# Attention values made transposed, two heads in column tiles, with 1/sum folded into the turning of the probabilities

### What does this kernel compute?

```python
# branch A: 3 groups x 4 head slots, head size 64; s = q k^T / 8 + bias, causal, window and dilation of the group
p = exp(s - max(s)); den = sum(p); o_g = (p @ v_g) / den
o_a[slot] = sum over g of softmax_g(max + log(den)) * o_g      # 4 slots x 64
# branch B: 8 heads; s = q k^T / 8 + cq - ck (cumulated log forget gates), causal
o_b[head] = softmax(s) @ v                                      # 8 heads x 64
merged = sigmoid(g_A) * (o_a @ w_branch_a) + sigmoid(g_B) * (o_b @ w_branch_b)
x = x + merged @ w_out
x = x + routed_ffn(rmsnorm(x))      # 32 experts, 12.6 MB of weights each
```

### What does the change do?

The probabilities are no longer turned by a transpose. VectorE makes, for each head of a pair, a diagonal matrix that holds 1/sum (`diag`, from `anti`, the identity in reversed order), and the turning is a product of the probabilities with it, which scales at the same time. The product with the values has the values as stationary matrix (64 wide) and the turned probabilities moving, and the two heads of a pair write the two halves of a bank's partitions, in turns (`blocks` has the head innermost). What comes out is `oT` itself; ScalarE copies it out pair by pair. The batches of scaling (`attn_out`) and the turning of the outputs go. `probsT` has three buffers instead of four. `oT` moves to `reg_n`, `mT` to `reg_t` and `junk` to `reg_r`, with a wait for `bgu_ok` before the first write of `junk`.

```diff
--- before.py
+++ after.py
@@ -100,7 +100,7 @@
 def blocks(p):
 
     kind, t, _ = PAIRS[p]
-    return [(i, g, k) for i in range(2) for g in range(GROUPS if kind == "a" else 1) for k in range(t + 1)]
+    return [(i, g, k) for g in range(GROUPS if kind == "a" else 1) for k in range(t + 1) for i in range(2)]
 
 
 
@@ -109,6 +109,7 @@
 PER_GB = 3 * KB
 FILLS = NGB * PER_GB
 LATE = 24
+NPT = 3
 HI_AT = {11: (1, 2)}
 LO_AT = {10: (0, 1), 11: (3, 4)}
 
@@ -197,8 +198,7 @@
 
         h = reg_n[:, :].rearrange("p (t d) -> p t d", t=TT)
         oflat = reg_n[:, :]
-        o_a = oflat[:, 0:TT * SLOTHEADS * HD].rearrange("p (t d) -> p t d", t=TT)
-        o_b = oflat[:, TT * SLOTHEADS * HD:TT * (SLOTHEADS * HD + FW)].rearrange("p (t d) -> p t d", t=TT)
+        oT = oflat[:, 0:6 * SEQ].rearrange("p (k s) -> p k s", k=6)
         hn_hi = reg_n_r[:, :].rearrange("p (t d) -> p t d", t=TT)
         hn_lo = hT_hi_f[:, :].rearrange("p (t d) -> p t d", t=TT)
 
@@ -216,8 +216,8 @@
         qk = reg_a[:, :].rearrange("p (t d) -> p t d", t=TT)
         sq = reg_b[:, 2048:2048 + TT * BANK].rearrange("p (t d) -> p t d", t=TT)
         qkT = reg_b[:, :].rearrange("p (k s) -> p k s", k=QKW // P)
-        mT = reg_n[:, :].rearrange("p (k s) -> p k s", k=KB)
-        junk = reg_t[:, :].rearrange("p (t d) -> p t d", t=TT)
+        mT = reg_t[:, :].rearrange("p (k s) -> p k s", k=KB)
+        junk = reg_r[:, D + BANK:2 * D]
         bgu = reg_r_r[:, 0:D]
         bgu_raw = reg_r[:, D:2 * D]
         bdown = reg_r[:, 2 * D:3 * D]
@@ -232,7 +232,6 @@
 
         vflat = vflat_t[:, :]
         hw = TT * TOPK * NE
-        oT = vflat[:, 0:6 * SEQ].rearrange("p (k s) -> p k s", k=6)
         x1T = vflat[:, 512:512 + KB * SEQ].rearrange("p (k s) -> p k s", k=KB)
         hit = reg_r[:, D:D + hw].rearrange("p (t k e) -> p t k e", t=TT, k=TOPK)
         ghit = reg_r[:, D + hw:D + 2 * hw].rearrange("p (t k e) -> p t k e", t=TT, k=TOPK)
@@ -248,7 +247,8 @@
             return reg_a[:, at[0] - n:at[0]]
 
         probs = [take(2 * GROUPS * SEQ).rearrange("p (i c) -> p i c", i=2) for _ in range(2)]
-        probsT = [take(BANK) for _ in range(4)]
+        probsT = [take(BANK) for _ in range(NPT)]
+        diag = [take(2 * P).rearrange("p (i c) -> p i c", i=2) for _ in range(2)]
 
         GW = GROUP * SLOTS
         xT = [reg[:, SLOT:SLOT + 4 * GW].rearrange("p (k s) -> p k s", k=4) for reg in (reg_a, reg_b)]
@@ -341,8 +341,8 @@
             "fstep", "fexp", "fln", "logf_ok", "cum_ps", "cum_ok"))
         ck_ok = sem("ck_ok")
         sc_ps, sc_add, mx, nmx, pr_ok = (sem(n) for n in ("sc_ps", "sc_add", "mx", "nmx", "pr_ok"))
-        pT_ps, pT_ok, pv, rden_ok, o_ok = (sem(n) for n in ("pT_ps", "pT_ok", "pv", "rden_ok", "o_ok"))
-        oT_ps, oT_act, oT_dve, br_ps, br_mul = (sem(n) for n in ("oT_ps", "oT_act", "oT_dve", "br_ps", "br_mul"))
+        pT_ps, pT_ok, pv, rden_ok, diag_ok = (sem(n) for n in ("pT_ps", "pT_ok", "pv", "rden_ok", "diag_ok"))
+        oT_ok, br_ps, br_mul = (sem(n) for n in ("oT_ok", "br_ps", "br_mul"))
         mT_ok, wo_ps, x1_ok = sem("mT_ok"), sem("wo_ps"), sem("x1_ok")
         sq2, norm2, std2, hn_ok, x1T_ps, x1T_act, x1T_dve = (sem(n) for n in (
             "sq2", "norm2", "std2", "hn_ok", "x1T_ps", "x1T_act", "x1T_dve"))
@@ -465,7 +465,7 @@
             in_chunk_read(sp, NIN - 1)
             for c in range(2):
                 expert_load(sp, 0, c, False)
-            sp.wait_ge(oT_ps, 2)
+            sp.wait_ge(sc_ps, NPAIR)
             expert_load(sp, 1, 0, True)
 
             sp.wait_ge(gate_ps, NGB // 2)
@@ -698,17 +698,20 @@
                             round_chunk(c, slice(half * KB // 2, (half + 1) * KB // 2))
                 if what == "turn":
                     act.wait_ge(pT_ps, n + 1)
-                    if n >= 4:
-                        act.wait_ge(pv, n - 3)
+                    if n >= NPT:
+                        act.wait_ge(pv, n - NPT + 1)
                     w = len(PIECES[n][1]) * P
-                    act.activation(probsT[n % 4][:, 0:w], bank(4)[:, 0:w], ACT.Copy).then_inc(pT_ok, 1)
+                    act.activation(probsT[n % NPT][:, 0:w], bank(4)[:, 0:w], ACT.Copy).then_inc(pT_ok, 1)
+                if what == "values" and (n + 1 == len(PIECES) or PIECES[n + 1][0] > PIECES[n][0]):
+                    p = PIECES[n][0]
+                    kind, t, s0 = PAIRS[p]
+                    act.wait_ge(pv, n + 1)
+                    act.activation(oT[:, s0 // 2 + (0 if kind == "a" else 2), t * P:(t + 1) * P],
+                                   bank(6 + p % 2)[:, 0:P], ACT.Copy).then_inc(oT_ok, 1)
                 if what == "fill" and n % (2 * PER_GB) == 2 * PER_GB - 1:
                     if n // (2 * PER_GB):
                         gates_out(n // (2 * PER_GB))
 
-            act.wait_ge(oT_ps, 1)
-            act.activation(oT[:, :, 0:P], ps[0][:, 0:6 * P].rearrange("p (k s) -> p k s", k=6),
-                           ACT.Copy).then_inc(oT_act, 1)
             gates_out(NGB // 2 - 1)
             act.wait_ge(gate_raw, NGB // 2)
             for j in range(KB):
@@ -722,11 +725,14 @@
                                   ebias_in, 16)
             act.dma_start(bdown[0:NE, :], a["b_down"][0]).then_inc(ebias_in, 16)
 
+            act.wait_ge(bgu_ok, 1)
             for i in range(2 * TT):
                 t, n = i // 2, i % 2
                 act.wait_ge(x1_ok, i + 1)
+                if i:
+                    act.wait_ge(sq2, i)
                 hs = slice(n * BANK, (n + 1) * BANK)
-                act.activation(junk[:, t, hs], xres[:, t, hs], ACT.Square,
+                act.activation(junk, xres[:, t, hs], ACT.Square,
                                accum_out=ssq[:, t, n:n + 1]).then_inc(sq2, 1)
                 if n == 0:
                     act.wait_ge(x1T_ps, i + 1)
@@ -905,20 +911,22 @@
 
             dve.wait_ge(consts, 13)
 
-            def attn_out(n, u0, u1, src, dst):
-
-                dve.wait_ge(pr_ok, u1)
-                dve.reciprocal(rden[:, u0:u1], den[:, u0:u1]).then_inc(rden_ok, 1)
-                dve.wait_ge(rden_ok, n)
-                dve.wait_ge(pv, 1 + max(i for i, (p, _) in enumerate(PIECES) if 2 * p < u1))
-                dve.tensor_tensor(dst.rearrange("p (u d) -> p u d", d=HD), src.rearrange("p (u d) -> p u d", d=HD),
-                                  rden[:, u0:u1].unsqueeze(2).to_broadcast([P, u1 - u0, HD]), ALU.mult).then_inc(o_ok, 1)
+            def weights(p):
+
+                dve.wait_ge(pr_ok, 2 * p + 2)
+                dve.reciprocal(rden[:, 2 * p:2 * p + 2], den[:, 2 * p:2 * p + 2]).then_inc(rden_ok, 1)
+                dve.wait_ge(rden_ok, p + 1)
+                for i in range(2):
+                    dve.tensor_scalar(diag[p % 2][:, i, :], anti[:, :], rden[:, 2 * p + i:2 * p + i + 1], None,
+                                      ALU.mult).then_inc(diag_ok, 1)
 
             for what, p in ATTENTION:
                 if what != "scores":
                     continue
                 kind, t, s0 = PAIRS[p]
                 nk = keys(p)
+                if p:
+                    weights(p - 1)
                 dve.wait_ge(sc_ps, p + 1)
                 if p >= 2:
                     dve.wait_ge(pT_ps, 1 + max(i for i, (v, _) in enumerate(PIECES) if v == p - 2))
@@ -954,14 +962,7 @@
                     if p in LO_AT[c]:
                         half = LO_AT[c].index(p)
                         rest_of_chunk(c, slice(half * KB // 2, (half + 1) * KB // 2))
-                if p == NPA + 1:
-                    attn_out(1, 0, NUA, bank(6), o_a.rearrange("p t d -> p (t d)"))
-                if p == NPA + FH // 2 + 1:
-                    attn_out(2, NUA, NUA + FH, bank(7), o_b[:, 0, :])
-            attn_out(3, NUA + FH, NU, bank(6), o_b[:, 1, :])
-
-            dve.wait_ge(oT_ps, 2)
-            dve.tensor_copy(oT[:, :, P:SEQ], ps[1][:, 0:6 * P].rearrange("p (k s) -> p k s", k=6)).then_inc(oT_dve, 1)
+            weights(NPAIR - 1)
 
             for j in range(KB):
                 dve.wait_ge(br_ps, j + 1)
@@ -1295,26 +1296,25 @@
             def turn(n):
 
                 p, bs = PIECES[n]
-                pe.wait_ge(pr_ok, 2 * p + 2)
+                pe.wait_ge(diag_ok, 2 * p + 2)
                 if n:
                     pe.wait_ge(pT_ok, n)
                 for m, (i, g, k) in enumerate(bs):
                     o = g * keys(p) + k * P
-                    last = pe.transpose(bank(4)[:, m * P:(m + 1) * P], probs[p % 2][:, i, o:o + P], ident[:, :])
+                    last = pe.matmul(bank(4)[:, m * P:(m + 1) * P], probs[p % 2][:, i, o:o + P], diag[p % 2][:, i, :],
+                                     start=(m == 0), stop=True, skip_group_check=True)
                 last.then_inc(pT_ps, 1)
 
             def values(n):
                 p, bs = PIECES[n]
                 kind, t, s0 = PAIRS[p]
                 pe.wait_ge(pT_ok, n + 1)
-                if p == NPA + FH // 2:
-                    pe.wait_ge(o_ok, 1)
```

(17 more changed lines are left out.)

### Where does the old version spend its time?

One profiled execution on the slowest core, in us unless ns is written; L12 is line 12 of the kernel. 1 busy time (PEld: TensorE's weight loads), 2 busy tenths in 40 slices (PEclk: granted clock), 3 DMA queues, 4 the chain that ended last, 5 costly groups with the idle time before them and its releaser, 6 DMA issues.

```text
span 1185.0 us, 13269 instructions
## 1 busy us (share of the span) xinstructions
PE 1091.7 (92%) x5329; PEld 528.4 (45%) x5329; DVE 242.4 (20%) x412; ACT 186.7 (16%) x347; POOL 112.8 (10%) x210
## 2 busy tenths in 40 slices
PE   8999999999999888998898889989999998889887
PEld 7888989663334332432343324323433432233222
DVE  6558642151001010100111101101110100010001
ACT  5325533131001000100010001000100110010000
POOL 2110000200110001000100010001000110100000
PEclk9999999988999999999999999989999999999999
DMA  7754235948999999999999999999999999999996
GB/s 266 257 179 176 73 144 193 398 176 315 428 430 426 428 427 428 428 429 428 429 429 428 430 427 430 428 428 430 428 427 427 430 428 428 430 428 429 425 431 264
DMA packets 47695, 440.24 MB, mean 371 GB/s; under 512 B 5952, under 2 KB 8592, under 8 KB 22960
## 3 DMA queue, kind: packets, MB, share of 16 engines
q1 hardware_dynamic: 46864, 438.61, 88.9%
q10 hardware_dynamic: 800, 1.18, 0.3%
HBM read 438.71 MB, written 1.07 MB: 371 GB/s over the span
## 4 chain that ended last, share of the span: by engine, by line
PE 50%; DMA 37%; ACT 1%; issue 1%; DVE 0%; SPq 0%; DVEq 0%
DMA ring<-in_w_gate_up 37%; PE ps L1480 23%; PE ps L1505 8%; PE ps L1225 3%; PE ps L1439 3%; PE ps L1514 2%; PE ps L1392 2%; PE ps L1357 2%; PE ps L1316 1%; PE ps L1291 1%; PE ps L1453 1%; PE ps L1467 1%; PE ps L1303 1%; PE ps L1447 0%; PE ps L1165 0%
## 5 line engine op out<-in xcount | busy, mean ns | idle before, releaser
L1505 PE MATMUL ps<-ring,reg_r 128*64 128x512 f32 x1024 | 226.8, 594 | 9.6 <-ACT reg_r L773 9.6
L1480 PE MATMUL ps<-ring,reg_b 128*64 128x512 f32 x768 | 185.5, 632 | 48.5 <-DMA ring<-in_w_gate_up 48.5
L1124 DVE TENSOR_SCALAR reg_r<-ps 128x512 f32<-128x512 f32 x32 | 22.1, 692 | 758.0 <-PE ps L1480 758.0
L1505 PEld LDWEIGHTS ps<-ring,reg_r 128*64 128x64 f32 x1024 | 83.8, 137 | 130.4 <-issue 125.6
L1480 PEld LDWEIGHTS ps<-ring,reg_b 128*64 128x64 f32 x768 | 56.3, 145 | 173.4 <-issue 106.4
L1480 PE MATMUL ps<-ring,reg_a 128*64 128x512 f32 x512 | 114.1, 596 | 3.9 <-DMA ring<-in_w_gate_up 3.9
L768 ACT ACTIVATE reg_r<-reg_r 128x512 f32<-128x512 f32 x32 | 20.2, 630 | 477.5 <-DVE reg_r L1124 477.5
L606 POOL TENSOR_TENSOR vals_r<-halves,vals 128x128 fp32r<-128x128 f32 x31 | 12.4, 399 | 771.0 <-PE ps L1447 771.0
L1480 PEld LDWEIGHTS ps<-ring,reg_a 128*64 128x64 f32 x512 | 35.1, 137 | 73.8 <-issue 66.9
L1480 PE MATMUL ps<-reg_a,reg_b 128*64 128x512 f32 x256 | 57.9, 594 | 4.5 <-DMA reg_a<-in_w_gate_up 4.5
L1480 PE MATMUL ps<-gates,reg_a 128*64 128x512 f32 x256 | 57.8, 593 | 3.8 <-DMA gates<-in_w_gate_up 3.8
(11 more groups left out here) (214 smaller groups left out, 984.0 us busy)
## 6 DMA issues: line engine op xcount, KB each, us to landing
ring<-in_w_gate_up SPq DMA_DIRECT2D x80, 2048.0 KB, 23.8
ring<-in_w_down SPq DMA_DIRECT2D x63, 2048.0 KB, 21.7
reg_b<-in_w_gate_up SPq DMA_DIRECT2D x16, 2048.0 KB, 23.6
gates<-in_w_gate_up SPq DMA_DIRECT2D x16, 2048.0 KB, 25.6
reg_a<-in_w_gate_up SPq DMA_DIRECT2D x16, 2048.0 KB, 27.3
ring<-in_w_in SPq DMA_DIRECT2D x11, 2048.0 KB, 9.3
ring<-in_w_out SPq DMA_DIRECT2D x2, 2048.0 KB, 10.6
xres<-in_x SPq DMA_DIRECT2D x4, 512.0 KB, 13.0
```

The source lines that it names most:

```text
L1124: dve.tensor_scalar(glu_g, bank(4), LIMIT, None, ALU.min).then_inc(g_ok, 1)
L1480: mm = pe.matmul(bank(4 + w)[n * SLOTS:(n + 1) * SLOTS, :], xT[k // 4][:, k % 4, u * SLOTS:(u + 1) * SLOTS], slot[:, at_c:at_c + BANK], st ...
L1505: last = pe.matmul(bank(6)[n * SLOTS:(n + 1) * SLOTS, :], midT[:, b, j, :], slot[:, b * D + n * BANK:b * D + (n + 1) * BANK], start=(j == ...
```

### How fast was the old version?

| | before |
|---|---|
| median of 3 runs | 1182.15 us (1181.24 to 1184.9) |
| profiled execution, its own time | 1186.77 us |
| span of its trace | 1185.0 us |
| TensorE matmul busy | 1091.7 us, 92% |
| VectorE, ScalarE busy | 242.4 us, 186.7 us |
| granted TensorE clock, mean | 0.982 |
| bytes read from HBM | 438.71 MB |

### What was expected?

The prediction took TensorE's work up to the branch products, plus new waits, to bound the kernel: +7.1 - 7.1 - 2.8 + 2.0 = -0.8 us, no measurable change. It forecast 1181.4 us, range 1177.5 to 1187.

### Did it help?

Run time stayed within half a per cent, up by 0.37%.

| | before | after |
|---|---|---|
| median of 8 runs | 1182.39 us (1181.24 to 1188.12) | 1188.15 us (1184.93 to 1189.62) |
| ratio of after to before | | 1.0037, 95% interval 1.0020 to 1.0054 |
| profiled execution, its own time | 1186.77 us | 1189.62 us |
| span of its trace | 1185.0 us | 1186.8 us |
| first turning to first branch product | 67.62 us | 71.63 us |

The kernel became slower, by the ratio 4.4 us (2.4 to 6.4 us). The runs of either kernel spread over some 5 to 7 us, so the medians alone, 5.8 us apart, say less than the ratio. The stretch that the change rewrites can be read in the traces without that spread: from the first turning of probabilities to the first branch product TensorE's granted clock is 1.00 throughout in every trace here.

The account below looks back on a forecast made before the run.

Parts of the forecast that it names:

- TensorE sets the pace of the attention, and its time passes on: Attention, 128 to 197 us: TensorE busy in all but about 0.8 us; the experts' start moves one for one with its end.
- Turnings add 7.1 us: Turning of 60 probability blocks: two instructions of 0.118 us each instead of one of nearly that length, 7.1 us added.
- The turning of outputs, 2.8 us, goes outright: End of the attention's products: the outputs no longer need turning, which takes 2.8 us away.
- The values give 7.1 us back: Products with the values: two column tiles halve the 0.118 us of each of 120 instructions, so 7.1 us go.
- New waits, 2.0 us: Turnings wait for reciprocal and scalings: last pair some 1.2 us more, first and late pairs perhaps 0.8 us together.
- The other side: the tiles don't overlap, 1188 us: Value products of 128 columns: no overlap, 7.1 us not won back, about 1188 us; chance 0.23 for slower by over 0.3%.

### Why was the prediction wrong?

It forecast no measurable change, 1181.4 us; measured were 1188.15 us, outside its range, by the ratio 4.4 us slower. What the traces show of it lies in the attention: from the first turning of probabilities to the first branch product the kernel took 67.6 us before and 71.6 us after.

**The main cause.** Turning the probabilities by a product doubles the instructions (60 float32 transposes became 120 matmul instructions), and the gain that was to pay for it, value products at half width in two column tiles, came to 0.8 us instead of 7.1 us: TensorE pays about 0.25 us for each visit to column tiles, a group of value products between work at full width, and the kernel makes 18. The turnings by product alone, in the kernel before, made the stretch 6.3 us longer (74.0 us, kernel 1189.2 us). All other parts of the change without them made it 2.3 us shorter than before (65.3 us, kernel 1179.4 us). The two add up to the 4.0 us.

- **TensorE sets the pace of the attention, and its time passes on.** Right for the attention: TensorE was busy for 66.5 of 67.6 us before and 69.9 of 71.6 us after. How exactly it passes on is less sure. In the profiled executions the first branch product came 3.3 us later and the trace ended 1.8 us later; between them the granted clock of 250 to 275 us was 0.86 before and 0.93 after. And when the values of two pieces were put together, the stretch was 2.5 us longer than before, but the kernel 5.2 us by its ratio (3.4 to 6.9 us).
- **Turnings add 7.1 us.** Right within 0.3 us: TensorE's busy time grew by 6.86 us when they were added to the kernel before and fell by 6.82 us when they were taken out of the changed one. The stretch moved by 6.3 us both times, since 0.5 us of that work filled waits.
- **The turning of outputs, 2.8 us, goes outright.** Right, it left the trace and nothing came in its place; from its start to the next group's it took 2.6 us.
- **The values give 7.1 us back.** This is the step that failed. TensorE's busy time grew by 3.39 us in all; of that the turnings are +6.84 us and the outputs' turning -2.60 us, which leaves -0.85 us for the values. Two things make up the missing 6.2 us.
  - The visits, about 4.6 us. The overlap itself was there: both heads sent to one tile made a group of eight take 1.02 us instead of 0.59 us and the stretch 6.2 us longer. But 0.59 us is 0.15 us more than 8 x 0.055 = 0.44 us, which is what eight more instructions add to a group of eight, and the turning ahead of it became 0.09 us longer, together 0.24 us. Joining the values of two pieces took 9 visits away and 0.23 us of TensorE's busy time with each. Eleven more visits, with the same products, cost 3.9 us beside a longer last wait, 0.36 us each; these came behind fills, where going in costs 0.19 us and not 0.09 us.
  - The price of an instruction, about 1.6 us. The prediction took 0.118 us for each of the 120 and half of it as gain. Before the change they took 0.10 us (0.82 us for eight) and 0.09 us (0.36 us for four), after it 0.055 us. That saves about 5.5 us, not 7.1 us, if a visit has no price; from 5.5 us down to the 0.85 us that were measured is the 4.6 us of the visits, 0.26 us for each of 18.
  - The prediction took its half width price from expert products, which run in column tiles 16 and 32 instructions at a time with 512 columns each, where the price of a visit is lost in the length. Here a visit is 4 or 8 instructions of 128 columns. The Trainium skill, on the page TensorEngine Tiling (Array Packing), section Tiling Modes, under Key Properties, says that "Changing tiling mode (not just tile) drains the TensorE". The traces agree with that rule as far as they go: the weight load behind a visit stands idle for 0.17 us, with two tiles and with one, and so does the one ahead of it where the turnings are transposes; what the engine does in these gaps they don't show.
- **New waits, 2.0 us.** Over-sized: TensorE's idle time grew by 0.6 us, from 1.09 to 1.71 us. Only the last pair waits for its diagonals, 1.28 us where it waited 0.46 us for the exponentials; fills hide the reciprocal and the two scalings everywhere else. With the turnings as transposes the idle time was 2.23 us, so the slower turnings took 0.5 us off it.
- **The other side: the tiles don't overlap, 1188 us.** The time was nearly right by luck: the run with both heads in one tile refutes its reason.

So the sum should have read 6.8 - 0.8 - 2.6 + 0.6 = +4.0 us. The waits came 1.4 us cheaper than predicted, which hid a part of the miss on the values.

### What carries over to other kernels?

Column tiles pay per product and cost per visit: before moving small products into them, count how often TensorE has to change between tilings, and compare the price of a visit, here about 0.25 us behind a float32 product and 0.36 us behind a gate product, with what one visit saves (here 0.82 - 0.44 = 0.38 us on four blocks, and 0.36 - 0.22 = 0.14 us on two). The visits of four blocks gained a little, those of two blocks lost. Putting a scale into a turning isn't free in float32: a product takes two instructions of 0.11 us for each 128x128 block where a transpose takes one. A unit price must be taken from rows with the same group length, since a price read in long runs of equal work hides what is paid at their ends.

### What was not expected of the hardware?

- A group of eight value products took 0.59 us whether the two heads alternated at every product or came four instructions and four, and 1.02 us in one tile. The Trainium skill, TensorE: Matmul & The Clock Gate, Part 3 (The mechanism), says that matmuls start and end strictly in program order. The four-and-four run doesn't fit that: at 0.107 us in a tile, the second head could start only 3 x 0.107 = 0.32 us after the first, and the group would take about 0.3 us longer than with alternating heads. It didn't. The starts in its trace come in pairs, the two of a pair 0.013 us apart and a pair every 0.11 us, as with alternating heads, while with one tile they come singly every 0.11 us. That looks as if the second head's products start beside the first head's, ahead of their place in the program, but the trace doesn't name the tile of an instruction, so it is argued and not shown.
- The granted clock fell for some microseconds where TensorE came back after 1.47 us of waiting for the last turned queries, ahead of the attention: over 120 to 124 us it was a mean of 0.65 before and 0.62 after the change, between the levels of 1.2 and 2.4 GHz. It fell in five of the eight traces; in those with only the turnings changed, with the four-and-four order and with the values of two pieces together it was 1.00, behind the same instructions and the same wait of 1.47 or 1.48 us. So this difference isn't of the change's making, and it may be part of the spread of the kernel's times.

```profile
120.00:124.00 4.00, 4.00 (x22) 3.34 (x21) 3.90 (x9) 1.31 (x4) 0.00 (x0) 0.62 0.13 47
```

```profile
120.00:124.00 4.00, 4.00 (x34) 3.69 (x34) 3.90 (x10) 1.31 (x4) 0.00 (x0) 1.00 0.25 94
```

These are the windows of the changed kernel and of the one with the four-and-four order: 22 against 34 matmuls in the same 4 us.
